# A two-layer diffusion backbone step on eight cores: prompt layers moved into the latents' attentions, and one attention's keys taken in two passes

### What does this kernel compute?

```
def _layer(x, mod, ...):                       # two layers, first the prompts, then the latents
    shift, scl, gate = split(mod, 3)           # mod = silu(c) @ w_ada[l] + b_ada[l]
    xn = _rmsnorm(x, norm_g) * (1 + scl) + shift
    q, k, v, z_a, h_c, b_c, c_c, z_c, u_p, z_p = split(xn @ w_in)      # 1024 -> 2816
    q, k = _rmsnorm per head (64 wide); new prompt keys and values are outputs
    latents: rotary on q and k; keys and values of 2048 latents + 256 cached ones
    attn = softmax(q k^T / 8) v * silu(z_a)    # 8 heads, 2 key heads
    conv = b_c * short_conv3(c_c * h_c) * silu(z_c)
    pool = pool_mix(u_p) * silu(z_p)
    return x + gate * (concat(attn, conv, pool) @ w_out), k, v
y = _rmsnorm(h, final_g)                       # after layer 2
```

### What does the change do?

P0 and P1 lose their places between the attentions. Their norms, keys, projections and output units become units of the attentions of S0[1] and S1[1], and their 8 items stand in the middle of these attentions' lists, which have 80 items each. The first attention starts after S0[0]'s queries and gates; its features, and the modulation parts (0, 4), (0, 5) and all six of layer 1, are units of that attention. The first attention of layer 1 takes, for two head pairs, 14 key tiles first and the last 4 tiles (K1[3]) at the end: the partial sums of the first pass are copied to a buffer and added after the second. So K1[3], its norm and the features of S1[0] are units of that attention, and S1[0]'s queries are units of S0[3]'s. Output units alternate with the query chains of another group. The order of S1's two groups is reversed. Buffers are laid out anew: three sets for queries, gates and features; the attention's result is written over its queries; prompt keys have a tile of their own; a second normed tile lies on layer 0's keys; xb's tiles 4 to 7 hold the prompt rows for a time, and the latents' rows are loaded there again.

```diff
+S1 = [("S", 1, g) for g in (0, 1)]
+LATENT = S0 + S1
+PARITY = {t: i % 2 for i, t in enumerate(LATENT)}
+PARITY[P0] = PARITY[P1] = 2
...
+def query_units(t, keys=()):
+    u = [("Q", t, 0), ("Z", t, 0)] + ([("RM", t)] if t[0] == "S" else []) + list(keys) + [("Q", t, 1)]
     u += [("QC", t, 0), ("Z", t, 1), ("Z", t, 2), ("QC", t, 1), ("QT", t, 0), ("Q", t, 2), ("Z", t, 3), ("QT", t, 1), ("Q", t, 3)]
     u += [("QC", t, 2), ("f", t, "zp1"), ("f", t, "zp0"), ("QC", t, 3), ("QT", t, 2), ("f", t, "u1"), ("QT", t, 3)]
-    u += [("f", t, x) for x in ("u0", "h0", "c0", "h1", "c1")] + [("PO", t, 1)]
+    return u
+
...
+def feature_units(t, first=("u0",)):
+    u = [("f", t, x) for x in tuple(first) + ("h0", "c0", "h1", "c1")] + [("PO", t, 1)]
...
+def woven(main, groups, first=0, last=None):
+
+    u, at = list(main[:first]), 0
+    span = main[first:last]
+    for i, x in enumerate(span):
+        u.append(x)
+        while at < len(groups) and (at + 1) * len(span) <= (i + 1) * len(groups):
+            u += groups[at]
+            at += 1
+    return u + [x for g in groups[at:] for x in g] + list(main[first + len(span):])
+
...
+ALL_KEYS = tuple(range(18))
+FIRST_KEYS = (12, 13, 14, 15, 8, 9, 10, 11, 0, 1, 2, 3, 16, 17)
+LAST_KEYS = (4, 5, 6, 7)
+SHORT = [(P0, j, (0, 1)) for j in range(4)], [(P1, j, (0, 1)) for j in range(4)]
+LONG = {t: [(t, j, ALL_KEYS) for j in range(4)] for t in LATENT}
+SEGMENTS = dict(LONG)
+SEGMENTS[S0[1]] = LONG[S0[1]][0:2] + SHORT[0] + LONG[S0[1]][2:4]
+SEGMENTS[S1[0]] = [(S1[0], 0, FIRST_KEYS), (S1[0], 1, FIRST_KEYS), (S1[0], 2, FIRST_KEYS + LAST_KEYS), (S1[0], 3, ALL_KEYS),
+                   (S1[0], 0, LAST_KEYS), (S1[0], 1, LAST_KEYS)]
+SEGMENTS[S1[1]] = LONG[S1[1]][0:2] + SHORT[1] + LONG[S1[1]][2:4]
...
+def attention_items(a):
+
+    return [(s, t, j, kt, n == 0, n == len(kts) - 1) for s, (t, j, kts) in enumerate(SEGMENTS[a]) for n, kt in enumerate(kts)]
...
+MODS = in_groups(mod_units(0, (4, 5))) + in_groups(mod_units(1, range(6)))
+QA, QB, QD = query_units(S0[0], [("KT", K0[3])]), query_units(S0[1]), query_units(S0[2])
+QE = query_units(S0[3])
+QP = {t: query_units(t, [("KT", t)]) for t in (P0, P1)}
 PROGRAM = [
-    (None, [("S", K0[0]), ("W3", 0), ("S", K0[1])] + mod_units(0, (0, 1, 2, 3)) + norm_units(K0[0])
-     + key_phase(K0, P0, (K0[2], K0[3], P0), True) + [("RL", S0[0]), ("KX", P0), ("KV", P0, 0), ("KV", P0, 1), ("KT", K0[3]),
-                                                      ("KC", P0), ("CK", 0)] + proj_units(P0, [("KT", P0)])),
-    (P0, halo_units(S0[0]) + norm_units(S0[0]) + proj_units(S0[0])[0:2]),
-    (None, mod_units(0, (4, 5)) + [("AT", P0, 3)] + proj_units(S0[0])[2:]),
-    (S0[0], [("Y", S0[1])] + halo_units(S0[1]) + norm_units(S0[1])[1:] + out_units(P0) + [("by", 20), ("RL", S0[1])] + proj_units(S0[1])),
-    (S0[1], [("Y", S0[2])] + halo_units(S0[2]) + [("AT", S0[0], 3)] + norm_units(S0[2])[1:] + out_units(S0[0]) + [("by", 20), ("RL", S0[2])]
-     + proj_units(S0[2])),
-    (S0[2], [("Y", S0[3])] + halo_units(S0[3]) + [("AT", S0[1], 3)] + norm_units(S0[3])[1:] + out_units(S0[1]) + [("by", 20), ("RL", S0[3])]
-     + proj_units(S0[3])),
-    (S0[3], [("W1",), ("S", K1[0]), ("AT", S0[2], 3)] + mixed_units(out_units(S0[2]), mod_units(1, range(6))) + [("by", 20), ("RL", K1[0]), ("RL", K1[1]), ("RL", K1[2])]
-     + mod_units(1, range(6))[5:] + [("by", 46)]
-     + norm_units(K1[0]) + [("W3", 1), ("S", K1[1]), ("CK", 1)] + key_phase(K1[0:3], None, (K1[2],)) + [("S", P1)]),
-    (None, [("Y", P1), ("AT", S0[3], 3), ("N", P1, 0), ("N", P1, 1)] + out_units(S0[3]) + [("N", P1, 2), ("N", P1, 3)]
-     + [("W2",), ("KT", K1[2]), ("RL", K1[3]), ("RL", S1[0]), ("KX", P1), ("KV", P1, 0), ("KV", P1, 1),
-        ("S", K1[3]), ("KC", P1)] + proj_units(P1, [("KT", P1)])),
-    (P1, norm_units(K1[3]) + [("KV", K1[3], 0), ("KV", K1[3], 1)]),
-    (None, [("RM", K1[3]), ("KC", K1[3]), ("AT", P1, 3)] + halo_units(S1[0]) + proj_units(S1[0], [("KT", K1[3])])),
-    (S1[0], [("Y", S1[1])] + halo_units(S1[1]) + norm_units(S1[1])[1:] + out_units(P1, True) + [("by", 20), ("RL", S1[1])] + proj_units(S1[1])),
-    (S1[1], [("AT", S1[0], 3)] + out_units(S1[0], True) + [("by", 20)]),
+    (None, [("S", K0[0]), ("WQ", 0), ("S", K0[1])] + mod_units(0, (0, 1, 2, 3)) + norm_units(K0[0])
+     + key_phase(K0, (K0[2], K0[3]), True) + [("WF", 0), ("CK", 0)] + [u for u in QA if u[0] != "f"]),
+    (S0[0], [("RL", S0[1])] + halo_units(S0[0]) + woven([("f", S0[0], "zp1"), ("f", S0[0], "zp0")] + feature_units(S0[0], ("u1", "u0"))
+                                                        + [("Y", S0[1])] + halo_units(S0[1]) + normed_units(S0[1]) + QB[0:14], MODS)
+     + QB[14:] + [("S", P0)] + feature_units(S0[1])),
+    (S0[1], [("Y", P0), ("AT", S0[0], 3)] + normed_units(P0) + [("KV", P0, 0), ("KV", P0, 1), ("KC", P0)] + woven(QP[P0], singly(out_units(S0[0])), 1, 12)
+     + feature_units(P0) + [("by", 34), ("RL", S0[2]), ("Y", S0[2])] + halo_units(S0[2]) + normed_units(S0[2]) + QD[0:6] + [("by", 48)]
+     + woven(QD[6:], singly(out_units(P0))) + feature_units(S0[2])),
+    (S0[2], [("AT", S0[1], 3)] + out_units(S0[1])[0:2] + [("RL", S0[3]), ("Y", S0[3])] + out_units(S0[1])[2:3] + halo_units(S0[3])
+     + out_units(S0[1])[3:4] + normed_units(S0[3]) + woven(QE[0:8], singly(out_units(S0[1])[4:8])) + QE[8:] + feature_units(S0[3])
+     + [("S", K1[0]), ("S", K1[1])]),
+    (S0[3], [("W1",), ("AT", S0[2], 3), ("Y", K1[0]), ("RL", K1[0]), ("RL", K1[1]), ("O", S0[2], 0, 0), ("N", K1[0], 0), ("N", K1[0], 1),
+             ("O", S0[2], 0, 1), ("N", K1[0], 2), ("N", K1[0], 3), ("XE", K1[0]), ("W3", 1), ("O", S0[2], 1, 0), ("O", S0[2], 1, 1), ("Y", K1[1]),
+             ("KV", K1[0], 0), ("KV", K1[0], 1), ("O", S0[2], 2, 0), ("RM", K1[0]), ("KC", K1[0]), ("N", K1[1], 0), ("N", K1[1], 1),
+             ("O", S0[2], 2, 1), ("N", K1[1], 2), ("N", K1[1], 3), ("XE", K1[1]), ("O", S0[2], 3, 0), ("KT", K1[0]), ("O", S0[2], 3, 1), ("CK", 1),
+             ("KV", K1[1], 0), ("KV", K1[1], 1), ("S", K1[2]), ("RL", K1[2]), ("RL", S1[0]), ("RM", K1[1]), ("KC", K1[1]), ("idle", 12), ("Y", K1[2]),
+             ("idle", 8), ("KT", K1[1]), ("N", K1[2], 0), ("N", K1[2], 1), ("N", K1[2], 2), ("N", K1[2], 3), ("XE", K1[2]), ("idle", 6), ("KV", K1[2], 0),
+             ("KV", K1[2], 1), ("RM", K1[2]), ("KC", K1[2]), ("Q", S1[0], 0), ("RM", S1[0]), ("Z", S1[0], 0), ("Z", S1[0], 1), ("KT", K1[2]),
+             ("Q", S1[0], 1), ("QC", S1[0], 0), ("idle", 8),
+             ("QT", S1[0], 0), ("Q", S1[0], 2), ("QC", S1[0], 1), ("idle", 8), ("QT", S1[0], 1), ("Q", S1[0], 3), ("QC", S1[0], 2),
+             ("idle", 8), ("QC", S1[0], 3), ("QT", S1[0], 2), ("Z", S1[0], 2), ("QT", S1[0], 3)]),
+    (S1[0], [("AT", S0[3], 3), ("RL", K1[3])] + [x for i in range(4) for x in out_units(S0[3])[2 * i:2 * i + 2] + [("S", K1[3], i)]]
+     + [("W2",), ("Z", S1[0], 3), ("idle", 6), ("Y", K1[3]), ("idle", 6)]
+     + normed_units(K1[3]) + [("idle", 8), ("RL", S1[1]), ("KV", K1[3], 0), ("KV", K1[3], 1), ("RM", K1[3]), ("KC", K1[3])]
+     + halo_units(S1[0]) + [("f", S1[0], "zp1"), ("f", S1[0], "zp0"), ("idle", 6), ("KT", K1[3]), ("by", 40)]
+     + feature_units(S1[0], ("u1", "u0")) + halo_units(S1[1]) + [("S", P1), ("Q", S1[1], 0), ("RM", S1[1]), ("Z", S1[1], 0), ("Q", S1[1], 1), ("QC", S1[1], 0),
+        ("Z", S1[1], 1), ("QT", S1[1], 0), ("Q", S1[1], 2), ("QC", S1[1], 1), ("Z", S1[1], 2), ("QT", S1[1], 1), ("Q", S1[1], 3), ("QC", S1[1], 2),
+        ("Z", S1[1], 3), ("QC", S1[1], 3), ("QT", S1[1], 2), ("idle", 4), ("QT", S1[1], 3)]),
+    (S1[1], [("Y", P1), ("AT", S1[0], 1)] + normed_units(P1) + [("KV", P1, 0), ("KV", P1, 1), ("KC", P1)]
+     + woven(QP[P1], singly(out_units(S1[0], True)), 1, 12) + feature_units(P1) + [("by", 34)] + [("f", S1[1], x) for x in ("zp1", "zp0", "u1", "u0")]
+     + [("by", 48)] + out_units(P1, True) + feature_units(S1[1], ())),
     (None, [("AT", S1[1], 3)] + out_units(S1[1], True)),
 ]
...
+        kv0 = T("kv0", [128, 2304 + 18 * 132], BF16)
+        kvp = T("kvp", [128, 512 + 4 * 132], BF16)
+        qg = T("qg", [128, 3, 2, 2048], BF16)
+        mixf = T("mixf", [128, 3, 4, 512], BF16)
+        junk = T("junk", [128, 1024], BF16)
...
+        def mix(t):
+            return qT(t)
...
+                    s, t, j, kt, start, stop = items[idx]
+                    KT, V = kv_of(t)
+                    q = qT(t)
                     st = 2 * (idx % 2)
...
+                    if t[0] == "P":
+                        wait_once(("act_kt", t))
+                    else:
+                        keys = K1 if t[1] else K0
+                        wait_once(("act_kt", keys[2] if t == S1[0] and kt in FIRST_KEYS else keys[3]), ("act_ck", t[1]))
...
+                def gated(end):
+
+                    s = closed[end]
+                    t, j, kts = SEGMENTS[a][s]
+                    e.wait_ge(*at("pv", a, end - 1))
+                    if not ends_head(a, s):
```

(85 more changed lines are left out.)

493 lines of the change are left out of this document (230 added, 263 removed).

### Where does the old version spend its time?

The page is one execution under the profiler, slowest core; times in us unless marked ns, Lnnn a source line. Parts: engine busy times, 40 slices in busy tenths (PEclk is TensorE's granted clock), DMA queues, the critical chain, the costliest instruction groups (busy, mean ns, idle before and its releaser), DMA issues.

```text
span 1139.4 us, 21127 instructions; the slowest of 8 cores (1127.2 to 1139.4 us)
## 1 busy us (share of the span) xinstructions
PE 868.2 (76%) x7894; PEld 442.2 (39%) x7996; DVE 521.0 (46%) x955; ACT 622.5 (55%) x800; POOL 353.2 (31%) x405
## 2 busy tenths in 40 slices
PE   2466875777989898998888765598667797888765
PEld 0155433334434444444433343353343343344332
DVE  0047765373365345634632134447646634553113
ACT  0156323015778777777874676723222266777981
POOL 2134430242432244034322122355026134404004
PEclk9988998689999999999988977889878888999897
DMA  8899301840400000000035759324000002000001
GB/s 210 270 260 185 103 1 28 107 70 18 123 1 2 1 11 1 2 1 11 1 65 177 222 53 205 59 36 94 1 1 1 1 2 102 1 2 38 38 1 74
DMA packets 41061, 73.51 MB, mean 65 GB/s; under 512 B 8896, under 2 KB 17344, under 8 KB 40960
## 3 DMA queue, kind: packets, MB, share of 16 engines
q1 hardware_dynamic: 27360, 52.07, 15.0%
q0 software_dynamic: 13600, 20.09, 12.2%
HBM read 78.85 MB, written 9.45 MB: 78 GB/s over the span
## 4 chain that ended last, share of the span: by engine, by line
PE 50%; DVE 14%; ACT 12%; issue 10%; DMA 8%; POOL 4%; SPq 2%; DVEq 1%; ACTq 0%; POOLq 0%
PE pp L613 10%; PE pp L650 9%; PE pp L749 7%; PE pp L718 7%; ACT pt L950 6%; PE pp L565 5%; DMA wo<-w_ada 3%; PE pp L586 3%; DVE R L1002 2%; ACT xn L829 2%; PE pp L481 2%; SPq L1596 2%; PE pp L501 2%; PE pp L524 1%; PE pp L542 1%
## 5 line engine op out<-in xcount | busy, mean ns | idle before, releaser
L950 ACT ACTIVATE pt<-pp 128x1024 bf16<-128x1024 f32 x448 | 435.4, 1022 | 163.0 <-PE pp L718 144.6
L613 PE MATMUL pp<-xn,wi 128*128 128x512 bf16 x730 | 180.9, 391 | 11.5 <-DVE R L1159 7.1
L1471 POOL TENSOR_TENSOR xb<-R,xb 128x512 f32<-128x512 f32 x56 | 71.0, 1270 | 195.8 <-DVE R L1226 193.5
L749 PEld LDWEIGHTS pp<-V,pt 128*128 128x128 bf16 x2368 | 84.6, 100 | 64.6 <-issue 61.3
L613 PEld LDWEIGHTS pp<-xn,wi 128*128 128x128 bf16 x768 | 71.9, 100 | 88.8 <-issue 10.1
L749 PE MATMUL pp<-V,pt 128*128 128x65 bf16 x2368 | 103.2, 198 | 1.7 <-ACT pt L950 1.7
L1226 DVE TENSOR_TENSOR R<-pp,gbc 128x512 f32<-128x512 f32 x64 | 44.0, 690 | 112.4 <-PE pp L650 112.4
L718 PE MATMUL pp<-qg,KT 64*128 64x512 bf16 x576 | 92.5, 398 | 0.2
L565 PE MATMUL pp<-wi,xn 128*128 128x512 bf16 x237 | 67.4, 420 | 11.4 <-DVE qg L1124 7.7
L501 PE MATMUL pp<-identb,R 128*128 128x128 bf16 x480 | 44.2, 264 | 41.5 <-DVE R L1002 25.4
L1398 POOL TENSOR_TENSOR rs<-ss,half 128x8 f32<-128x8 f32 x42 | 73.0, 1737 | 8.9 <-POOL ss L1391 8.7
(11 more groups left out here) (165 smaller groups left out, 1202.7 us busy)
## 6 DMA issues: line engine op xcount, KB each, us to landing
wo<-w_ada SPq DMA_DIRECT2D x48, 256.0 KB, 7.0
xb<-xs SPq DMA_DIRECT2D x4, 2048.0 KB, 18.8
wi<-w_in POOLq DMA_DIRECT2D x2, 3072.0 KB, 52.7
qg<-w_ada SPq DMA_DIRECT2D x24, 256.0 KB, 4.4
R<-w_ada SPq DMA_DIRECT2D x24, 256.0 KB, 6.2
wi<-w_in POOLq DMA_DIRECT2D x4, 1024.0 KB, 27.2
ys<-xb SPq DMA_DIRECT2D x8, 512.0 KB, 2.6
mixf<-rows POOLq DMA_DIRECT2D x13, 256.0 KB, 8.5
```

What stands on the lines that cost most here:

```text
L613: mm = first(e.matmul(banks[b], lhsT=wi[:, k, FEATS[name]:FEATS[name] + 128], rhs=xn[:, k, :], start=(k == 0), stop=(k == 7)))
L749: mm = e.matmul(banks[4 + ab][:, 66 * i:66 * i + 65], lhsT=pt[:, idx % NPT, ab * 512 + i * 128:ab * 512 + (i + 1) * 128], rhs=V[:, vt, ab, ...
L950: e.activation(out=pt[:, idx % NPT, :], in_=pp[:, st * 512:(st + 2) * 512], func=AF.Exp, scale=0.125)._wait_ge(*at("st", a, idx)).then_inc ...
L1471: e.tensor_tensor(out=x, in0=R3[:, m % 2, :], in1=x, op=ALU.add)._wait_ge(*at("dve_om", t, i, nn)).then_inc(*up("pool_acc", t, i, nn))
```

### How long did it take before?

| what | value |
|---|---|
| time, median of 3 runs | 1150.73 us (1149.43 to 1153.65) |
| profiled execution, slowest core | span 1139.4 us (the cores: 1127.2 to 1139.4) |
| TensorE (PE) busy | 868.2 us, 76% |
| ScalarE (ACT) busy | 622.5 us, 55% |
| VectorE (DVE) busy | 521.0 us, 46% |
| GpSimd (POOL) busy | 353.2 us, 31% |
| mean granted TensorE clock | 0.906 of full speed |
| chain that ended last | PE 50%, DVE 14%, ACT 12%, issue 10%, DMA 8% |
| DMA | 73.51 MB, mean 65 GB/s |

### Faster or slower?

Slower: a run takes 7.6% more time than it did.

The changed kernel is slower: 1237.94 us (median of 5 runs) against 1150.73 us, a ratio of 1.076 (95% interval 1.072 to 1.080). The forecast was 1052 us.

The account below looks back on a forecast made before the run. TensorE was taken to bound the kernel where the change acts; 1150.7 - 85 (bare stretches) - 35 (583 to 741 us) - 21 (opening) + 44 (returning projections) = 1054 us. Predicted: 1052 us, range 1012 to 1100 us.

Parts of the forecast that it names:

- Busy time scaled by the clock, divided by 0.98 and by the busy share of 0.90, makes 182 us of 267: 85 us less: Stretches without a long attention (171 to 267, 741 to 912 us): their work, put between attention items, takes 85 us less.
- The 0.98 and 0.90: Granted clock and TensorE busy share that the forecast assumed for work put between attention items.
- the 161 us of full-speed work behind the forecast: TensorE's busy time in the 267 us without a long attention, scaled by the clock; forecast to take 182 us.
- The 44 us that I charged: Cost of P0's twenty projections coming back as units: 40 us, or 44 with the idle share.
- the gain from 583 to 741 us (35 us of 55): Where the modulation units stand: 158 us would become 103, 55 less; 35 counted, as layer 1's first keys need fresh rows and weights.
- The opening ... should end near 150 us: The opening of 171 us gives up P0's twenty projections: 21 us less, then limited by DMA and S0[0]'s query chain.
- the way to the other side: In one long in-order list, modulation loads and rotation chains hold TensorE and stretch the attentions: about 1165 us; slower, chance 0.05.
- The modulation loads: Weight loads for modulation, eight parts in the first attention, each of which might hold TensorE and stretch the attentions.

### Why was the prediction wrong?

**The main cause.** The changed kernel gives TensorE the same work (792 us at full speed against 796, medians of the cores) and lets it stand still for 329 us instead of 260, and the low clock (busy at half speed) costs 105 us instead of 78. The work moved out of the bare stretches, those without a long attention, kept its waits between the items of the attentions, and the denser lists added waits to attentions that had few. By unit, the waits at projections and output units grew by 41 us, mainly for VectorE to empty a PSUM bank, at query transposes by 21 us, at transposes of attended heads by 17 us, and 16 us are one wait for weights; norms, keys, pooling and modulation gave back some 41 us. TensorE runs in program order, so a unit that waits for a chain through ScalarE, VectorE and GpSimd also holds the scores behind it: one query transpose waited 5.3 us, ScalarE had no exp for 6.1 us, and the matmuls after it ran at half clock.

**Failed: "Busy time scaled by the clock, divided by 0.98 and by the busy share of 0.90, makes 182 us of 267: 85 us less".** The forecast put the work of the bare stretches between attention items and priced it as if TensorE were busy there for 0.90 of the time at a clock of 0.98. The 0.98 and 0.90 were read from an attention of 106 us with 28 projection and output units in an order with few waits, and taken as a property of attentions. They belong to that list. On the slowest core of the changed kernel all six attentions are at 0.82 to 0.90 of the clock and 0.71 to 0.81 busy. The direct test: with a prompt's projections set bare again, the bare part took 61 and 62 us for the two prompts, and the attentions got 65 and 60 us shorter. Twenty projections with their norms and keys (41 to 43 us of full-speed work) cost about the same in either place, and that kernel was, if anything, the faster one (1.073 against 1.076 of the time before). Where the forecast divides full-speed work by 0.88, the moved units in the attentions ran at 0.65 and 0.68 (42.6 us in 65.2, 41.1 in 60.5). By an estimate from these two figures the 161 us of full-speed work behind the forecast take about 240 us and not 182, and most of the 85 us is gone. The 44 us that I charged for the twenty projections of the prompt taken out of the opening were 65 with norms and keys.

Even the third attention of the first layer, whose units for TensorE didn't change, rose from 106 to 130 us. With its output units together again, as in the kernel before, it took 119 us, at a clock of 0.97; for another 9.7 us ScalarE works on eight row squares for the next layer, put between this attention's last exp and the next one's first.

The Trainium skill, in Perfetto Trace Analysis, section Optimization Strategy, says that where the busiest engine changes over time, interleaving the stretches may improve performance, and then asks to find what blocks the engine's gaps. The forecast took the first half for granted, and no run here shows a gain from it for the prompts; the second half is what decided. The same page, section Identifying the Most-Contended Engine, warns that TensorE's busy share is no good measure of how near it is to its limit, since matmuls are pipelined. The trace agrees with the warning and shows another reason: on the slowest cores TensorE was busy for 868 and then 909 us with the same 790 us of full-speed work, as the low clock stretches it.

**Failed: the gain from 583 to 741 us (35 us of 55).** These 158 us held the last attention of the first layer with modulation units and the first keys of the next layer. The same rule gave 55 us less, and I discounted it, for fresh rows and weights, by too little: with other units in its list that attention now takes 148 us. It and the first attention of the second layer take 148 and 170 us for 86 and 103 us of full-speed work. With the query transposes set further behind their queries, and a halo ahead of the key rotation that held GpSimd, they took 143 and 156 us and the kernel fell from 1.076 to 1.062 of the time before; TensorE's waits for rotated queries went from 39.6 to 24.0 us. Taking out the idle entries, which hold units back in these two lists, did not help: the first of the two rose to 160 us and the second fell to 166 us (ratio 1.086, its interval overlaps 1.076's).

**Failed: "The opening ... should end near 150 us".** The opening was to lose the prompt's twenty projections and with them 21 us. It ended at 165 us with 28 us less work in it. One wait of 16.0 us for the gate and feature weights did this, since their fetch was moved behind the key units on GpSimd's queue; asked for early, the opening took 148 us and the kernel 1.065. The mechanism of the step was right, but the diff line that delayed the fetch was read over.

**Partly right: the way to the other side.** One long in-order list that ties loads and chains to the items was named as the danger, with 1165 us and a chance of 0.05. For the chains it is what happened, and the time was 73 us worse still. The loss to the low clock, which this way left out, grew by 27 us; where the rest of the 73 us lies was not worked out. The modulation loads, named first there, are not it: on the slowest cores TensorE's waits for them were 56 us before and 52 us after.

**The clock.** The median core loses 96 us more than before, 69 us by standing idle and 27 us by running at half clock. The second follows the waits: with 70 us of useless matmuls put ahead of the waiting units, idle time fell by 43 us, the loss to the clock by 33 us, and the time did not change. The Trainium skill, TensorE: Matmul & The Clock Gate, section HAM oscillation — how this bites in real kernels, puts the penalty at the throttled time times one half. By that page it would be an estimated 43 us more here (300 against 214 us at half clock); the traces give 27 us, since TensorE was idle for a part of that time. The same page, section What's actually happening, says that the throttled state is the default and activity releases it, with two levels, 1.2 and 2.4 GHz. On the levels this trace agrees: its clock records hold 0.5 and 1.0 only.

**What stays open.** In hundredths of the time before, the single edits took off 1.4 (query transposes further behind their queries), 1.1 (weights asked for early), 0.4 (output units together again, within the noise) and, beyond what it gives the kernel before, 1.5 (the power left out), of 7.6 in all. They were not run together; if they only added, 3 would be left. Most of the length sits in the long lists of the first, second and last attention (168, 218 and 224 us). That the prompts' units cost as much in the last two as bare, and that weaving output units isn't the reason, is shown; which of the many short waits carries it was not isolated. An obvious rival was not tried: units inside an attention take turns in two PSUM banks, bare ones in eight, and the waits at projections and output units grew most. With the prompts' units bare again the waits at projections fell from 53 to 31 us, but others took their place, so banks alone would not have saved the forecast. Two passes over the keys and the new buffer layout were not tried alone.

### What carries over to other kernels?

Don't price moved work at the best stretch's busy share and clock: split the span into full-speed work, idle time and the loss to the low clock, and ask of each moved unit what it waits for and what stands behind it in the engine's order. Work put between the items of a loop helps only if what it waits for is done when its turn comes, its input and the bank that it writes to as well; otherwise, on an engine that runs in order, it holds up the very work that it was to hide behind. Sum the waits by the unit that waits and not only by the longest rows, as many short ones can grow most. When code moves a phase, look also at where its loads are issued, and at what is put between the last item of one loop and the first of the next.

### What did the runs show of the hardware?

- Useless matmuls can be free: 70 us of them, ahead of waits, left the span where it was (median core 1223.3 and 1219.7 us) and raised the mean clock from 0.88 to 0.92.
- After waits of 1.8 and 1.0 us at the start of the third attention (the transpose of an attended head and the output unit behind it) four score matmuls took 1.03 us in place of 0.61, and after waits of 1.9 and 1.3 us likewise. In the kernel before, waits of 1.6 and 1.8 us, 12 us apart in the middle of its dense attentions, brought no such fall. The changed kernel:

```profile
565.56 0.38 PE L751 MATMUL pp<-identb,att 128*128 128x128 bf16 x4 [1.76 <-DVE att L1415]
566.93 1.87 PE L764 MATMUL pp<-wo,qg 128*128 128x512 bf16 x4 [0.99 <-DVE qg L1319]
568.73 1.03 PE L841 MATMUL pp<-qg,kv 64*128 64x512 bf16 x4
...
573.09 0.61 PE L841 MATMUL pp<-qg,kv 64*128 64x512 bf16 x4
```

- GpSimd takes 1.65 us (median of 42) for a power over 128x8 elements, more than for a bf16 product over 128x512 (1.23 us, median of 24). A product over the same 128x8 took a mean of 0.27 us.
